# Attention scores: the keys' low part copied out of the banks by ScalarE, and added to the high part on VectorE

## The edit

ScalarE gets a new step, `scores_low`: it waits for the two products of a part (`s_s`) and for the probabilities of the unit before to have been read (`s_pn`), and copies the low part's 2x144 columns out of the banks into `prob`. It stands in ScalarE's list ahead of the weight block of the step after the product. VectorE's `score_sums`, at the same place in its list as before, waits for that copy too (`s_lo`) and adds the high part in the bank to `prob` in place, where it reduced both parts out of the bank.

```diff
+        s_lo = sem("s_lo")
...
+                    def scores_low(u, part):
+
+                        n = G * UNITS + u
+                        act.wait_ge(s_s, ONE + 2 * n + part + 1)
+                        if n:
+                            act.wait_ge(s_pn, n)
+                        copy(prob[:, 2 * part:2 * part + 2, :], S[:, :, KEYS:2 * KEYS]).then_inc(s_lo, 1)
+
...
+                    ahead = {s: [] for s in range(G_BLKS + 1)}
...
+                        ahead[at[u] + 1].append((scores_low, u, 0))
+                        ahead[at[u] + 2].append((scores_low, u, 1))
...
+                        for f, *a in ahead[s]:
+                            f(*a)
                         if s < G_BLKS:
                             split_high(n4, s + LEAD)
                         for f, *a in todo[s]:
...
                     def score_sums(u, part):
 
-                        dve.wait_ge(s_s, ONE + 2 * (G * UNITS + u) + part + 1)
-                        if G + u:
-                            dve.wait_ge(s_pn, G * UNITS + u)
+                        n = G * UNITS + u
+                        dve.wait_ge(s_s, ONE + 2 * n + part + 1)
+                        dve.wait_ge(s_lo, 2 * n + part + 1)
                         to = prob[:, 2 * part:2 * part + 2, :]
-                        both = S[:, :, 0:2 * KEYS].rearrange("p b (s k) -> p b k s", s=2)
                         if h == 0 and u % 2 == 0 and part == 0:
-                            nc.vector.tensor_reduce(to[:, 0, CHUNK:KEYS], both[:, 0, CHUNK:KEYS, :], AX.X, ALU.add)
+                            nc.vector.tensor_tensor(to[:, 0, CHUNK:KEYS], S[:, 0, CHUNK:KEYS], to[:, 0, CHUNK:KEYS], ALU.add)
                             nc.vector.tensor_tensor(to[:, 0, 0:CHUNK], S[:, 0, 0:CHUNK],
                                                     cst[:, C_MASK:C_MASK + CHUNK], ALU.add)
-                            nc.vector.tensor_reduce(to[:, 1, :], both[:, 1, :, :], AX.X, ALU.add).then_inc(s_sm, 1)
+                            nc.vector.tensor_tensor(to[:, 1, :], S[:, 1, 0:KEYS], to[:, 1, :], ALU.add).then_inc(s_sm, 1)
                         else:
-                            nc.vector.tensor_reduce(to, both, AX.X, ALU.add).then_inc(s_sm, 1)
+                            nc.vector.tensor_tensor(to, S[:, :, 0:KEYS], to, ALU.add).then_inc(s_sm, 1)
```

## What the kernel has to compute

```python
def _gqa_sink_attend(q, k, v, mask, sinks):
    s = jnp.einsum('bcqhgd,bckhd->bchgqk', q, k) * (HEAD_DIM ** -0.5)
    s = jnp.where(mask[None, :, None, None, None, :], s, NEG_INF)
    p = jax.nn.softmax(jnp.concatenate([s, sink], axis=-1), axis=-1)[..., :-1]
    return jnp.einsum('bchgqk,bckhd->bcqhgd', p, v)
# queries in chunks of 64; keys of a chunk: 16 meta tokens, the chunk before, the chunk itself (144)
h = h + jnp.concatenate([silu(pg) * pool_out, silu(ag) * attn_out], -1) @ w_out
```

## The kernel as it stood

| | before |
|---|---|
| median of 3 runs | 1188.44 us (1187.92 to 1189.0) |
| the profiled execution | 1188.63 us, span 1186.2 us |
| TensorE matmul busy | 1171.9 us (99%) |
| TensorE weight load busy | 993.5 us (84%) |
| VectorE busy | 888.9 us (75%) |
| ScalarE busy | 617.7 us (52%) |
| granted TensorE clock | 1.0 of full speed, the whole span |
| chain that ended last | TensorE 95%, VectorE 3%, ScalarE 1%, issue 1% |

### One profiled run, no edit

The page is one execution under the profiler, slowest core; times in us unless marked ns, Lnnn a source line. Parts: engine busy times, 40 slices in busy tenths (PEclk is TensorE's granted clock), DMA queues, the critical chain, the costliest instruction groups (busy, mean ns, idle before and its releaser), DMA issues.

```text
span 1186.2 us, 17280 instructions
## 1 busy us (share of the span) xinstructions
PE 1171.9 (99%) x5882; PEld 993.5 (84%) x5882; DVE 888.9 (75%) x1545; ACT 617.7 (52%) x1400; POOL 116.4 (10%) x133
## 2 busy tenths in 40 slices
PE   7999999999999999999999999999999999999998
PEld 7988888898898988888878888888888888888887
DVE  4578788778786886678788786887877987756676
ACT  5743356555664655643465555655644444444442
POOL 0000012011040120000011030220400000100001
PEclk9999999999999999999999999999999999999999
DMA  7354329454577323354348263292236544553443
GB/s 234 90 164 159 95 89 213 143 185 157 157 161 186 117 86 119 98 169 162 96 111 201 81 213 109 87 234 84 80 122 219 175 142 133 183 181 121 139 150 133
DMA packets 85486, 171.26 MB, mean 144 GB/s; under 512 B 8464, under 2 KB 11792, under 8 KB 85264
## 3 DMA queue, kind: packets, MB, share of 16 engines
q1 hardware_dynamic: 72000, 129.08, 35.1%
q0 software_dynamic: 13120, 40.90, 14.1%
q10 hardware_dynamic: 288, 0.28, 0.1%
HBM read 157.64 MB, written 46.14 MB: 172 GB/s over the span
## 4 chain that ended last, share of the span: by engine, by line
PE 95%; DVE 3%; issue 1%; ACT 1%; DMA 0%; SPq 0%; ACTq 0%; DVEq 0%
PE R L1423 17%; PE R L1418 17%; PE R L1419 17%; PE R L1707 3%; PE R L1705 3%; PE R L1706 3%; PE OP L1707 2%; PE S L1707 2%; PE S L1705 2%; PE OP L1705 2%; PE OP L1706 2%; PE S L1706 2%; PE S L1574 1%; PE OP L1598 1%; PE OP L1423 1%; PE OP L1419 1%
## 5 line engine op out<-in xcount | busy, mean ns | idle before, releaser
L957 DVE TENSOR_TENSOR wl<-raw,wh 128x512 fp32r<-128x512 f32 x384 | 278.5, 727 | 228.1 <-ACT wh L609 227.2
L609 ACT ACTIVATE wh<-raw 128x512 fp32r<-128x512 f32 x384 | 240.7, 629 | 353.9 <-PE OP L1707 165.9
L1418 PE MATMUL R<-act_h,wh 128*128 128x512 f32 (+2 forms) x1056 | 380.9, 365 | 1.1 <-issue 1.1
L1419 PE MATMUL R<-act_l,wh 128*128 128x512 f32 (+2 forms) x1056 | 378.5, 364 | 0.0
L1423 PE MATMUL R<-act_h,wl 128*128 128x512 f32 (+2 forms) x1056 | 364.6, 365 | 0.0
L1418 PEld LDWEIGHTS R<-act_h,wh 128*128 128x128 f32 x1056 | 198.3, 188 | 30.4 <-issue 1.9
L1419 PEld LDWEIGHTS R<-act_l,wh 128*128 128x128 f32 x1056 | 198.6, 188 | 28.6
L1423 PEld LDWEIGHTS R<-act_h,wl 128*128 128x128 f32 x1056 | 189.2, 188 | 32.3
L1705 PE MATMUL R<-wh,mix_h 128*128 128x512 f32 x168 | 65.4, 389 | 0.0
L1707 PE MATMUL R<-wh,mix_l 128*128 128x512 f32 x168 | 65.4, 389 | 0.0
L1706 PE MATMUL R<-wl,mix_h 128*128 128x512 f32 x168 | 65.4, 389 | 0.0
(11 more groups left out here) (250 smaller groups left out, 1957.9 us busy)
## 6 DMA issues: line engine op xcount, KB each, us to landing
raw<-w_in_blocks SPq DMA_DIRECT2D x271, 256.0 KB, 2.7
wsum<-w_out_in POOLq DMA_DIRECT2D x24, 1024.0 KB, 11.7
raw<-wsum SPq DMA_DIRECT2D x64, 256.0 KB, 2.7
raw<-w_out_in SPq DMA_DIRECT2D x48, 256.0 KB, 3.2
c<-xcat SPq DMA_DIRECT2D x32, 256.0 KB, 3.5
out<-c POOLq DMA_DIRECT2D x28, 256.0 KB, 2.9
mixed<-xcat SPq DMA_DIRECT2D x10, 512.0 KB, 5.3
mx<-mixed SPq DMA_DIRECT2D x8, 512.0 KB, 3.5
```

Source lines behind the costliest of these rows:

```text
L609: return nc.scalar.activation(dst, src, ACT.Copy)
L957: return nc.vector.tensor_tensor(dst, a, b, ALU.subtract)
L1418: mm(o, wh[:, b, w], xh, start=(k == 0), stop=False)
L1419: mm(o, wh[:, b, w], xl, start=False, stop=False)
```

## Forecast, written ahead of the run

TensorE, busy 99% of the span at full granted clock, was taken as the bound; -3.5 us from late sums and +4 us of new waits gave +0.5 us, so 1189.0 us, between 1184.5 and 1194.5 us.

## On the chip

The edit cost 0.71% of the run time.

The changed kernel took 1196.2 us (1195.79 to 1196.8, 4 runs) against 1188.18 us (1186.81 to 1189.0, 4 runs): a ratio of 1.0071, with a 95% interval of 1.0059 to 1.0084. It is slower by 8.0 us. The profiled execution took 1195.79 us, its span is 1192.7 us.

A forecast was written before the change was run, and what follows sets the result against it.

The forecast's parts named there:

- The sum now stands behind a longer chain: Unit's second score pair: ScalarE's scores wait, copy and high part, then VectorE's low part precede the sum, ending at 299.2.
- the slack of 0.4 us: Worked unit before the change: a reduce behind the low part would end near 298.8, TensorE came back at 299.17.
- the unit that it worked out: The unit with weight-block loads at 296.18, high part at 296.66, low part at 297.33, and TensorE back at 299.17.
- 0.2 us of new wait in some 20 of 32 units, 4 us: Second score pair: with the slack just gone, 0.2 us of new wait in some 20 of 32 units, 4 us.
- The 12 late sums shrink by 0.29 us each, 3.5 us: Where VectorE is late for its own reasons, 12 weight-load waits shrink by about 0.29 us each, 3.5 us.
- the sum of -3.5 + 4 us: Whole kernel: shorter late waits against new waits behind the longer chain, claimed to come to +0.5 us.
- VectorE's time saved counts only where TensorE waits for it: Waits for the first pair's sums: 5.7 us in all, about the most to win; VectorE's other saved time becomes idle.

## Afterwards

### Why the prediction was wrong

**The main cause of the measured outcome.** The change put ScalarE's wait for the scores, and for the normalisation of the unit before, ahead of a weight block's high part. VectorE makes that block's low part before it comes to the sum, so work that used to be done in advance (0.63 us on ScalarE, and then 0.69 us on VectorE) came to stand between the scores and the sum that TensorE waits for. With the copy moved one place back, behind the high part, the kernel took 1184.75 us in place of 1196.2; with the copy left where it was and the sum moved ahead of the low part, 1186.83 us. Either cut of the chain takes away more than the whole loss of 8 us. In the trace TensorE's weight loads waited 6.9 us longer for VectorE: 5.7 to 10.1 us for the sums, 1.4 to 3.0 for the normalised probabilities, and a new 0.9 for a unit's queries. The copies' own work is not the cause: with the two waits and no copy at all the kernel took 1195.55 us. The rule that ScalarE's queue is strictly first in, first out is in the Trainium skill, "PSUM — Partial Sum Buffer", section "Engine vs sequencer instructions"; the trace agrees, since in all 64 places the next instruction of ScalarE is the high part, about 0.3 us behind the start of the copy (614.99 and 615.30).

**"The sum now stands behind a longer chain": right.** The prediction saw scores, copy, high part, low part and sum, and that the slack of 0.4 us was gone. In the unit that it worked out, it forecast the sum's end at 299.2 us against TensorE's return at 299.17; after the change the sum ended 0.15 us ahead of the next weight load, and nothing was lost.

**"0.2 us of new wait in some 20 of 32 units, 4 us": wrong in place and size.** It took one easy unit for all. The 24 units five blocks apart lost 0.8 us together; the 8 units of the two first groups lost 3.2 + 4.2 = 7.4 us, all of it in their third and fourth units, which follow four blocks behind the one before. With the copy ahead of the block in the later groups only, the kernel took 1187.43 us, no slower than the kernel before.

**"The 12 late sums shrink by 0.29 us each, 3.5 us": the step that failed.** The addition was indeed 0.30 us shorter (0.453 against 0.752), but the waits of the weight loads for the sums grew from 5.7 to 10.1 us. In a late unit VectorE used to find the high parts ready, since ScalarE had run ahead of it. Now ScalarE waits for what VectorE does last (up to 3.59 us for the normalisation), then copies and makes the high part, and VectorE stands idle meanwhile: 1.05 us ahead of one low part and 1.58 us ahead of the next, in one unit. The engine that was late is made later. The prediction took the longer chain into account only where VectorE was early, and priced the late sums as if nothing new stood ahead of them. So the sum of -3.5 + 4 us came to +8.0 us.

**The wait for the normalisation was not in the prediction at all.** The copy lands where the probabilities of the unit before still are. With the copies in a place of their own the kernel took 1192.09 us, so without this wait 4.1 of the 8 us come back, of which up to 1.7 us may be TensorE's clock (below), which stayed at 1.0 there; with the wait for the scores alone, and the old reduce, it took 1193.4 us, so the other wait is enough for 5.5 us. The two overlap and do not add up. Before these runs the wait for the normalisation was taken for 7 of the 8 us; that fell.

**"VectorE's time saved counts only where TensorE waits for it": right.** 20 us of VectorE's work taken away gave nothing in the changed order, and 3.1 us (1184.75 against 1187.88 for the kernel before, timed beside it) once the copy stood behind the block, where the waits for the sums fell from 5.7 to 3.3 us.

**A fall of TensorE's clock: 1.7 us of the profiled execution, in no term.** The windows of the trace after the change (us, busy time of each engine, granted clock as a share of full speed, DMA share, GB/s; the last one overlaps the first two):

```profile
613.00:616.00 3.00, 2.20 (x12) 1.39 (x10) 1.88 (x6) 0.93 (x2) 2.92 (x4) 1.00 0.30 89
616.00:619.00 3.00, 1.93 (x7) 1.61 (x8) 1.42 (x3) 1.36 (x4) 0.22 (x1) 0.81 0.91 114
619.00:622.00 3.00, 3.00 (x9) 2.34 (x9) 2.68 (x8) 2.82 (x9) 0.00 (x0) 0.62 1.10 204
...
614.00:617.00 3.00, 1.20 (x7) 0.54 (x6) 1.95 (x5) 0.93 (x2) 2.22 (x3) 1.00 0.35 35
```

The fall came in the third unit of the second half, and it shows in TensorE's own rows: products of 128x512 that had started 0.23 us apart (617.44 and 617.67) start 0.43 us apart from this one on (617.94, 618.37, 618.80):

```profile
617.94 0.63 PE L1436 MATMUL R<-act_h,wl 128*128 128x512 f32 x1
```

Ahead of it TensorE had paused twice for VectorE, 0.52 us until 614.95 and 1.35 us until 617.07, and between 614 and 617 it was busy 1.20 of 3 us. For a while the granted clock was at the lower of its two levels, 1.2 of 2.4 GHz: 0.19 x 3 + 0.38 x 3 = 1.7 us are missing in the second and third window. The mean granted clock of the profiled execution was 0.998 here and with the two waits and no copy, 0.999 with the wait for the scores alone, and 1.0 before, with the copies in a place of their own, and in both runs that cut the chain. How much of the measured 8 us this is, is not settled: of the four executions with the two waits and no copy, two had a mean clock of 1.0, and their spans (1192.6 and 1193.4 us) were no shorter than those at 0.998 (1192.5 and 1192.3 us). The Trainium skill, "TensorE: Matmul & The Clock Gate", section "What's actually happening", has these two levels, and the lower one after idle time; the trace agrees on the levels, and here the fall came after two short pauses with work between them.

**GpSimd's work beside VectorE, also in no term: at most about 1 us, and not the main cause.** In the third unit of a first group VectorE's normalisation can run beside two GpSimd operations, and is slower there (last section). In the first half it was clear of them before the change, and one low part took the delay, 1.70 us in place of 0.69; after the change two of its products did, 1.54 and 1.08 us in place of 0.42 and 0.22. By these rows VectorE lost an estimated 1 us more to GpSimd there, which can explain at most that much of the 3.2 us that the group lost. In the second half VectorE lost about 2 us to it before and after alike, by the same kind of estimate (1.51 and 1.08 us before, 1.25 and 1.16 after, in place of 0.15 to 0.42), while the group lost 4.2 us. With the sums moved ahead of the low part it lost about 2 us there too (1.56 and 1.28 us in place of 0.42), and by the starts of its products the group lost only 0.2 us against the kernel before: with the same delay and a short chain next to nothing is lost.

### What to carry to other kernels

An engine that prepares work in advance is worth its lead: before a wait is put into its list, look at what stands behind it, and at whether the engine waited for needs that work next. Work that two engines hand to each other is priced as the chain of all that stands in both lists between the wait and the result, and in the place where the engines are already late, not in one easy unit. When time is to be taken from a loaded engine, put the helper's part behind whatever the loaded engine takes from the helper in the same step.

### What was not expected of the hardware

Two of VectorE's operations took three to over four times their usual time where GpSimd worked beside them. In the timeline of the kernel before:

```profile
609.82 1.32 POOL L571 TENSOR_TENSOR scr<-scr,row_buf 128x512 f32<-128x512 f32 x1 [70.19 <-ACT scr L609]
...
609.91 1.51 DVE L1168 TENSOR_TENSOR scr<-scr,rden 128x256 f32<-128x256 f32 x1
...
611.22 1.12 POOL L579 TENSOR_TENSOR scr<-scr 128x527 f32<-128x527 f32 x1
...
611.34 1.08 DVE L1170 TENSOR_TENSOR pnm<-scr,rden 128x64 f32<-128x64 f32 x1
```

The second product of the normalisation took 1.51 us (its mean is 0.451), the third 1.08 us (its mean is 0.244), and each ended within 0.3 us of the GpSimd operation that had started just ahead of it (611.14 and 612.34). In the kernel before, this is where the third unit of the second half's first group falls behind. After the change it also happened in the first half:

```profile
173.53 1.54 DVE L1181 TENSOR_TENSOR scr<-scr,rden 128x256 f32<-128x256 f32 x1
...
174.99 1.08 DVE L1183 TENSOR_TENSOR pnm<-scr,rden 128x64 f32<-128x64 f32 x1
```

Before the change the same two took 0.42 and 0.22 us there (174.25 and 174.59), since GpSimd's first operation started only at 175.07. The Trainium skill, "SBUF — State Buffer", section "Who interferes with whom", says that a VectorE instruction with two inputs in SBUF contends with a GpSimd instruction that reads SBUF; the rows agree, as both inputs of these products lie there.
